# Gated attention's last head: half 0's squares summed inside the chunks, its factor ahead of all of half 1, weight tiles split ahead of half 1's rests

## The chip, the core and the metric

The kernel runs on one core of a Trainium2 chip. TensorE (PE) multiplies, VectorE (DVE) and ScalarE (ACT) work on whole columns, GpSimd (Pool) splits weights, SyncE (SP) issues loads. The metric is the device time of one execution in microseconds, as the median of several runs; lower is better.

## The reference

The program is two network blocks of two layers each over 1024 tokens of width 1024. The part at issue is the first layer of the second block, gated linear attention with four heads, and the projection behind it. What is computed there:

```python
def gla_mixer(h, w_in, w_a2, b_a, o_gain, w_out):
    proj = h @ w_in
    q, k, v, g, a_lr = split(proj)
    log_a = log_sigmoid(a_lr @ w_a2 + b_a) / 16.0
    o = gla_chunked(heads(q) * 128 ** -0.5, heads(k), heads(v), heads(log_a))   # 16 chunks of 64 tokens
    o = rms_norm(o, o_gain)          # over the 256 values of a head
    return (o * silu(g)) @ w_out

def gla_chunked(q, k, v, log_a):     # per head: state S_t = diag(a_t) S_{t-1} + k_t v_t^T ; o_t = q_t S_t
    ...

h = h + gla_mixer(rms_norm(h, norm_mixer[0]), ...)
```

The norm needs, for each token, the sum of squares of a head's 256 outputs; the factor is exp(-0.5 * ln(sum / 256 + eps)).

## The kernel before

Activations lie transposed: 128 features in the partitions, tokens along the columns, and **half** 0 and 1 are token columns 0 to 511 and 512 to 1023. Matrix products are done in three passes of a high and a low part (`hi*hi`, `lo*hi`, `hi*lo`, lines L850 to L852), so every operand has to be split first: high is a rounded copy, low is the rest.

Work is written out by hand, one program per engine, and engines meet at semaphores. Each engine, SP too, takes its own program strictly in the order in which it is written; a wait holds up all that stands behind it on that engine.

*The last head (number 3)* has its outputs in PSUM, two blocks of 128 values (v = 0, 1) by 1024 tokens (`slot(0)`, `slot(1)`). PE makes them in `gla_chunks`, in eight pairs of chunks b = 0 to 7; b = 0 to 3 are half 0. DVE runs the state through the chunks (`states`, 15 steps, L3097), and PE's pair b needs the state up to step 2b. Then, half by half: ACT squares the outputs (`half_squares`, L2142 and L2143), DVE adds the two blocks' squares (`half_squares_added`, L3160), PE sums over the partitions with a matrix of ones (`gla_square_sum`, L1356), ACT makes the factor (`out_half_factor`, Ln and Exp, L2157 and L2158, each with a table load), and DVE scales, gates and splits the outputs (`half_outs`, four operations for each v, L3142 to L3147). These are the column blocks k = 6 and 7 of `y_hi` and `y_lo`, the operand of the output projection. Blocks 0 to 5 are the earlier heads'; they come back from memory as one piece in `y_lo`, ACT rounds them into `y_hi` (`gated_high`), and the **rests** (low parts) are made by Pool for k = 0 to 3 (`gated_low`, two operations each, L705) and by DVE for k = 4 and 5 (`gated_rest`, L3153), each half on its own.

*The projection* (`w_gla_out`) works through eight weight tiles for half 0 (tiles 0 to 7) and the same eight again for half 1 (8 to 15), 24 matmuls each. PE begins tiles 0 and 1 early with k = 0 to 5 (`early_gout`), and comes back to k = 6 and 7 once half 0 of the last head is there. Tiles 2 and on are taken by `out_by_halves`; tile 2 needs the head's PSUM banks, so PE waits first until DVE has read them (`g_go`). Two buffers hold weight tiles. A tile is loaded by SP (L543), split by Pool (`split_tile`: a cast, L646, and four subtractions, L651; tile 2 by `split_parted`, L715 to L724, so that PE can begin at three quarters), used by PE, and the buffer is free again. SP loads tile n + 2 once tile n is split.

*SP's order* here: tiles 0 and 1; the six blocks of `y_lo` (`load_gated`, L571); then `load_early_x`; then tile 2 and the others in turn. `load_early_x` brings 1.5 MB of the residual x and waits for the count of square sums, two for each of four heads:

```python
def load_early_x():
    sp.wait_ge(S("g_ss"), 2 * 4)
    sp.dma_start(xr[:, 0:X_EARLY["gout"] * HALF]...)          # L576
```

*The orders at issue before.* PE: all chunks, sum of half 0, tile 0 (k = 0 to 5), sum of half 1, tile 1 (k = 0 to 5), then k = 6 and 7 of both. ACT: squares of half 0, squares of half 1, factor of half 0, rounding of half 1's blocks, factor of half 1, then the load of the rest of x (L1748, 2.5 MB). DVE: all state steps, addition of half 0, rests of half 0, addition of half 1, `half_outs` of both. Pool: tile 0, half 0's rests, tile 1, half 1's rests, tile 2, tile 3, then tiles 4 to 7 in a loop.

Of the kernel before, what the change touches and what calls it, by code (L numbers as in the profile page):

```python
# [20 lines left out]
T = 1024  # L21
# [96 lines left out]
def build(nc, dram, out):  # L118
# [123 lines left out]
    def slot(s, cols=1024):  # L242
        return ps[:, 2 * s:2 * s + 2, :].rearrange("p a b -> p (a b)")[:, 0:cols]
# [386 lines left out]
    def _(pool):  # L630
# [124 lines left out]
        for name, times, widths in STREAMS:  # L755
            if name == "w_even_in":
                for j, w in enumerate(widths):
                    split_tile(name, 0, j, w, widths, 0)
                    if j % 6 == 5:
                        recurrence(j // 6, j == 5)  # L760
                with pool.Fori(0, times - 1) as i:
                    for j, w in enumerate(widths):
                        split_tile(name, i + 1, j, w, widths, 0)
                        if j % 6 == 5:
                            recurrence(2 * i + 2 + j // 6)
                continue
            if name == "w_gla_in":

                split_tile(name, 0, 0, T, widths, 0)
                split_tile(name, 0, 1, T, widths, 0)  # L770
                split_tile(name, 0, 2, T, widths, 0)
                pool.wait_ge(S("h_ready"), h_base("oout_b", 2))
                whole_h(0, 0, t_f[0], 0)
                split_tile(name, 0, 3, T, widths, 0)
                whole_h(1, 0, t_f[1], 4)
                for n in range(NPAIR):
                    if n in (0, 3, 6):
                        causal(n // 3)
                    split_pair(n)
                causal(3)  # L780
                continue
            if name == "w_fox_in":
                for i in range(times):
                    for j, w in enumerate(widths):
                        split_tile(name, i, j, w, widths, 0)
                        if j == 2 and 1 <= i <= EARLY:
                            results_split((i - 1,))
                continue
            for half in range(passes(name)):
                if name == "w_gla_out" and half == 0:  # L790
                    pool.wait_ge(S("s_used"), again("s_used", 7 * NPAIR))
                    for j, w in enumerate(widths):
                        split_tile(name, 0, j, w, widths, 0)
                        for k in range(4):
                            gated_low(j, k)
                    split_parted(name, 2, T)
                    split_tile(name, 1, 1, T, widths, 0)
                    with pool.Fori(0, times - 2) as i:
                        for j, w in enumerate(widths):
                            split_tile(name, i + 2, j, w, widths, 0)  # L800
                    continue
                if name == "w_fox_out" and half == 0:
                    split_tile(name, 0, 0, T, widths, 0)

                    pool.wait_ge(S("w_used"), first[name] + 2)
                    results_split(range(EARLY, 6))
                    split_tile(name, 0, 1, T, widths, 0)
                    results_split(range(6, KT))
                    with pool.Fori(0, times - 1) as i:
                        for j, w in enumerate(widths):  # L810
                            split_tile(name, i + 1, j, w, widths, 0)
                    continue
                with pool.Fori(0, times) as i:
                    for j, w in enumerate(widths):
                        split_tile(name, i, j, w, widths, half * times * len(widths))
# [5 lines left out]
    def _(pe):  # L821
# [497 lines left out]
        def gla_chunks(i):  # L1319

            pe.wait_ge(S("g_kdt"), i + 1)
            pe.wait_ge(S("g_v"), 3 * i + 1)
            for r in range(4):
                if r >= 2:
                    pe.wait_ge(S("g_st"), 16 * i + 4 * (r - 1) + 1)
                for c in (0, 2, 1, 3):
                    n = 4 * r + c
                    if r == 1 and c < 2:
                        pe.wait_ge(S("g_v"), 3 * i + 2 + c)
                    lo = 64 * (n % 2)  # L1330
                    last = pe.matmul(kv_at(n), kdt[lo:lo + 64, (n // 2) * P:(n // 2 + 1) * P],
                                     vt[lo:lo + 64, (n // 2) * DV:(n // 2 + 1) * DV], start=True, stop=True)
                last.then_inc(S("g_kv"), 1)

                if r == 1:
                    pe.wait_ge(S("g_causal"), 2 * i + 2)
                if r in (1, 3):
                    for b in range(4 * (r // 2), 4 * (r // 2) + 4):
                        pe.wait_ge(S("g_st"), 16 * i + 2 * b + 2)
                        for v in range(2):  # L1340
                            o = slot(v)[:, b * P:(b + 1) * P]
                            pe.matmul(o, vt[:, b * DV + v * P:b * DV + (v + 1) * P], att[:, b * P:(b + 1) * P],
                                      start=True, stop=False)
                            for c in range(2):
                                n = 2 * b + c
                                if n == 0:
                                    continue
                                last = pe.matmul(slot(v)[:, b * P + c * 64:b * P + c * 64 + 64],  # L1348
                                                 st[:, (n % 8) * DV + v * P:(n % 8) * DV + (v + 1) * P],
                                                 qin[:, b * P + c * 64:b * P + c * 64 + 64], start=False, stop=(c == 1))  # L1350
                        last.then_inc(S("g_o"), 1)

        def gla_square_sum(i, b, o):

# [55 lines left out]
                last.then_inc(S("w_early"), 1)  # L1410

        pe.wait_ge(S("g_st"), 16 * 3 + 16)
        gla_square_sum(3, 0, 4)
        early_gout(0, range(6))
        gla_square_sum(3, 1, 5)
        pe.wait_ge(S("s_used"), again("s_used", 7 * NPAIR))
        end(pe)
        early_gout(1, range(6))
        early_gout(0, (6, 7))
        early_gout(1, (6, 7))  # L1420
        pe.wait_ge(S("g_go"), 5)
# [269 lines left out]
    def _(act):  # L1691
# [537 lines left out]
        act.wait_ge(S("yg_loaded"), again("yg_loaded", 16 * 6))  # L2229
        gated_high(0)  # L2230
        half_squares(0)
        half_squares(1)
        out_half_factor(0)
        gated_high(1)
        out_half_factor(1)
        act.wait_ge(S("a2_loaded"), 16 * 5)
# [301 lines left out]
    def _(dve):  # L2538
# [541 lines left out]
            line.sync()  # L3080
            dve.sem_inc(S("g_att"), 1)

        def states(i, between=None):

            if i:
                dve.wait_ge(S("g_vt"), again("g_vt", 3 * i))
            line(dve.memset(st[:, 0:DV], 0.0))
            dve.sem_inc(S("g_st"), 1)
            for n in range(15):
                if n % 4 == 0:  # L3090
                    dve.wait_ge(S("g_kv"), 4 * i + n // 4 + 1)
                if n == 7 and between:
                    between()
                if n + 1 >= 8:
                    if (n + 1) % 2 == 0:
                        dve.wait_ge(S("g_o"), 8 * i + (n + 1 - 8) // 2 + 1)
                STT(out=st[:, ((n + 1) % 8) * DV:((n + 1) % 8 + 1) * DV], in0=st[:, (n % 8) * DV:(n % 8 + 1) * DV],  # L3097
                    scalar=dec[:, n:n + 1], in1=kv_at(n),
                    op0=ALU.mult, op1=ALU.add).then_inc(S("g_st"), 1)
                dve.wait_ge(S("g_st"), 16 * i + n + 2)  # L3100
# [33 lines left out]

            TT_(t_f[out_][:, :], t_f[x][:, :], t_f[y][:, :], ALU.subtract).then_inc(S("t_sum"), 1)

        def half_outs(b):

            c = slice(b * HALF, (b + 1) * HALF)
            dve.wait_ge(S("g_rs"), 4 + b)  # L3140
            for v, y in enumerate(y_last):
                line(STT(out=y[:, c], in0=slot(v)[:, c], scalar=V("o_norm", v), in1=cum[:, c], op0=ALU.mult, op1=ALU.mult))  # L3142
                if b == 1 and v == 1:
                    dve.sem_inc(S("g_go"), 1)
                line(TT_(y[:, c], y[:, c], silu_g[v][b][:, :], ALU.mult))
                line(dve.tensor_copy(hcol(y_hi, b, 6 + v), y[:, c]))
                TT_(hcol(y_lo, b, 6 + v), y[:, c], hcol(y_hi, b, 6 + v).bitcast(F32), ALU.subtract).then_inc(S("g_y"), 1)  # L3147
# [50 lines left out]
        for i in range(1, 4):  # L3198
# [24 lines left out]
                evacuated(gg, 1, 7, silu_g[1][1][:, :])  # L3223
                evacuated(gg, 2, 5, silu_g[0][1][:, :])
            mask_and_copy(i)
            states(i)
            if i < 3:
                squares_added(i)
                evacuated(gg, 0, 5, att[:, 0:HALF])
# [1 line left out]
                outs_scaled(i)  # L3231
                evacuated(gg, 2, 6, att[:, HALF:T])
                sums(gg + 1)
        half_squares_added(0)
        gated_rest(0)
        half_squares_added(1)
        dve.wait_ge(S("g_g0"), 4)
        half_outs(0)
        half_outs(1)
        gated_rest(1)  # L3240
        dve.wait_ge(S("g_y"), 10)
# [378 lines left out]
```

## Time and profile before

| | us |
|---|---|
| median of 3 runs | 2937.58 |
| lowest, highest | 2936.39, 2941.55 |
| profiled execution | 2938.9 |
| its span, first to last instruction | 2937.2 |
| PE busy in the span | 2797.2 (95%) |
| DVE, ACT, Pool busy | 1802.7, 1096.9, 1456.2 |

The page gives each engine's busy time and the chain of work that ended last. The trace gives every instruction with its start, and what ended the idle time ahead of it. The last head's end lies at about 1835 to 1885 us of the span; half 0's projection ends at about 1908.

### The profile page before, as it was taken

The numbers are of one execution on the slowest core, as the hardware profiler recorded it, in microseconds if no ns is written. First come the engines' busy times: TensorE is split into PE (matmuls) and PEld (weight loads), VectorE is DVE, ScalarE is ACT, GpSimd is POOL, SyncE is SP. The second block draws the span as 40 slices with busy tenths as digits, with TensorE's granted clock in tenths as the row PEclk, the third lists the DMA queues.
The fourth block names the chain that finished last, engine by engine and source line by source line (L and its number), as shares of the span: only waits on it lengthen the run. The fifth ranks groups of instructions, "written<-read, shape, count | busy, mean of one in ns | idle before, by whom it ended". The sixth has DMA issues, their size and how long they took to land.

```text
span 2937.2 us, 38647 instructions
## 1 busy us (share of the span) xinstructions
PE 2797.2 (95%) x12918; PEld 2151.7 (73%) x12918; DVE 1802.7 (61%) x2281; ACT 1096.9 (37%) x1473; POOL 1456.2 (50%) x1787
## 2 busy tenths in 40 slices
PE   5999999998999999999989999999999999997997
PEld 3788888866878877787768777777676676774775
DVE  6679998988263612664586444563466666666453
ACT  5344434444120100000234333332466666665232
POOL 1344444457754443545755566777432222223775
PEclk8999999999999999999999999999999999999998
DMA  7522122155421132112331112433311000000433
GB/s 295 183 75 65 61 68 68 61 179 179 136 76 47 41 138 80 37 50 69 129 104 44 37 51 76 147 95 90 117 29 30 29 29 29 29 29 15 162 81 115
DMA packets 98697, 247.61 MB, mean 84 GB/s; under 512 B 7489, under 2 KB 27025, under 8 KB 97809
## 3 DMA queue, kind: packets, MB, share of 16 engines
q1 hardware_dynamic: 68784, 177.30, 19.2%
q10 hardware_dynamic: 29792, 68.73, 6.6%
q8 instruction: 73, 1.20, 0.2%
q14 instruction: 48, 0.39, 0.0%
HBM read 210.35 MB, written 35.65 MB: 84 GB/s over the span
## 4 chain that ended last, share of the span: by engine, by line
PE 74%; DVE 9%; POOL 7%; issue 4%; ACT 3%; DMA 3%; POOLq 0%; ACTq 0%; SPq 0%; DVEq 0%
PE ps L850 19%; PE ps L852 19%; PE ps L851 19%; POOL t_wl L651 4%; PE ps L1505 2%; POOL t_wl L692 2%; PE ps L1542 1%; PE ps L1285 1%; PE ps L1286 1%; PE ps L1287 1%; POOL t_wh L646 1%; DVE ps L2713 1%; DVE t_total L3372 1%; PE ps L1348 1%; DVE t_tmp L2815 1%
## 5 line engine op out<-in xcount | busy, mean ns | idle before, releaser
L850 PE MATMUL ps<-t_h_hi,t_wh 128*128 128x512 f32 x2208 | 896.5, 406 | 27.0 <-POOLq L654 5.6
L646 POOL CAST t_wh<-t_wst 128x1024 fp32r<-128x1024 f32 (+2 forms) x285 | 296.1, 1039 | 1215.5 <-PE ps L852 1102.1
L852 PE MATMUL ps<-t_h_hi,t_wl 128*128 128x512 f32 x2208 | 876.1, 397 | 0.0
L851 PE MATMUL ps<-t_h_lo,t_wh 128*128 128x512 f32 x2208 | 875.5, 396 | 0.0
L651 POOL TENSOR_TENSOR t_wl<-t_wst,t_wh 128x256 fp32r<-128x256 f32 (+2 forms) x1140 | 859.1, 784 | 22.8
L850 PEld LDWEIGHTS ps<-t_h_hi,t_wh 128*128 128x128 f32 x2208 | 416.5, 189 | 164.0 <-issue 45.1
L852 PEld LDWEIGHTS ps<-t_h_hi,t_wl 128*128 128x128 f32 x2208 | 416.3, 189 | 100.6
L851 PEld LDWEIGHTS ps<-t_h_lo,t_wh 128*128 128x128 f32 x2208 | 416.8, 189 | 99.4 <-issue 5.3
L2713 DVE SCALAR_TENSOR_TENSOR ps<-t_upad,t_vec,ps 128x1024 f32<-128x1024 f32 x224 | 275.5, 1284 | 7.1 <-DVE ps L2707 0.9
L850 PE MATMUL ps<-t_y_hi,t_wh 128*128 128x512 f32 x512 | 207.8, 406 | 14.5 <-POOLq L654 9.7
L852 PE MATMUL ps<-t_y_hi,t_wl 128*128 128x512 f32 x512 | 203.2, 397 | 0.0
L851 PE MATMUL ps<-t_y_lo,t_wh 128*128 128x512 f32 x512 | 202.0, 395 | 0.0
L1725 ACT ACTIVATE t_tmp<-t_xr 128x512 f32<-128x512 f32 x96 | 60.8, 633 | 315.4 <-DVE t_xr L2856 149.3
L2368 ACT ACTIVATE t_raw<-ps,t_gates_of,t_key_rs 128x512 f32<-128x512 f32 (+1 forms) x192 | 114.8, 669 | 46.0 <-PE ps L1505 39.6
L3344 DVE TENSOR_TENSOR t_raw<-t_raw,t_v_f 128x512 f32<-128x512 f32 (+1 forms) x192 | 101.1, 582 | 47.9 <-ACT t_v_f L2385 47.9
L850 PEld LDWEIGHTS ps<-t_y_hi,t_wh 128*128 128x128 f32 x512 | 96.7, 189 | 43.6 <-POOLq L654 10.9
L1996 ACT ACTIVATE t_up<-ps 128x512 f32<-128x512 f32 x32 | 19.2, 599 | 277.2 <-DVEq L2942 139.6
L2954 DVE SCALAR_TENSOR_TENSOR t_gs<-ps,t_vec,t_gs 128x1024 f32<-128x1024 f32 x16 | 20.5, 1284 | 161.7 <-PE ps L852 161.7
L852 PEld LDWEIGHTS ps<-t_y_hi,t_wl 128*128 128x128 f32 x512 | 96.7, 189 | 24.6
L851 PEld LDWEIGHTS ps<-t_y_lo,t_wh 128*128 128x128 f32 x512 | 96.9, 189 | 23.9 <-issue 1.2
L3372 DVE TENSOR_TENSOR t_total<-t_total,t_raw 128x512 f32<-128x512 f32 (+3 forms) x160 | 99.1, 651 | 8.4 <-ACT t_raw L2391 3.3
L2391 ACT ACTIVATE t_raw<-t_raw 128x512 f32<-128x512 f32 (+3 forms) x192 | 88.4, 517 | 6.6 <-DVE t_raw L3344 6.5
(411 smaller groups left out, 4470.7 us busy)
## 6 DMA issues: line engine op xcount, KB each, us to landing
t_wst<-w_even_in SPq DMA_DIRECT2D x40, 512.0 KB, 3.6
t_wst<-w_ple SPq DMA_DIRECT2D x64, 320.0 KB, 2.9
t_wst<-w_even_out SPq DMA_DIRECT2D x32, 512.0 KB, 3.6
t_wst<-w_fox_in SPq DMA_DIRECT2D x32, 512.0 KB, 3.6
t_modw<-w_mod SPq DMA_DIRECT2D x6, 2048.0 KB, 16.2
t_xr<-x_d ACTq DMA_DIRECT2D x5, 2048.0 KB, 12.1
t_wst<-w_gla_in SPq DMA_DIRECT2D x40, 256.0 KB, 2.9
t_wst<-w_odd_in_a SPq DMA_DIRECT2D x16, 512.0 KB, 3.6
```

The costliest lines, as they stand in the source:

```text
L646: pool.tensor_copy(wh[b][:, 0:w], wst[b][:, 0:w]).then_inc(S("w_high"), 1)
L651: pool.tensor_tensor(wl[b][:, c], wst[b][:, c], wh[b][:, c].bitcast(F32), ALU.subtract).then_inc(S("w_low"), 1)
L692: pool.tensor_tensor(lo[:, c], src[:, c], hi[:, c].bitcast(F32), ALU.subtract).then_inc(S("s_low"), 1)
L850: pe.matmul(o, w1, x1, start=start and k == 0, stop=False)
L851: pe.matmul(o, w1, x2, start=False, stop=False)
L852: last = pe.matmul(o, w2, x1, start=False, stop=stop and k == kts - 1)
L1725: A(sq_half(t), xh(*divmod(t, 8)), ACT.Square).then_inc(S("half_sq"), 1)
L2368: A(raw[i][hh][:, 0:n], bank(2 * S_SET[i] + hh, 0, n), ACT.Identity, bias=gates_of[:, 2 * b + hh:2 * b + hh + 1], scale=key_rs[:, 2 * b + ...
L2391: A(raw[i][hh][:, 0:n], raw[i][hh][:, 0:n], ACT.Exp).then_inc(S("f_exp"), 1)
L2713: line.go(STT(out=o, in0=s, scalar=w, in1=acc[a] if o is acc[a] else by_half(acc[a]), op0=ALU.mult, op1=ALU.add))
L3344: TT_(raw[i][hh][:, 0:n], raw[i][hh][:, 0:n], top_all(hh)[:, t0:HALF], ALU.subtract).then_inc(S("f_sub"), 1)
L3372: TT_(total[hh][:, t0:HALF], total[hh][:, t0:HALF], raw[i][hh][:, 0:n], ALU.add).then_inc(S("f_ac"), 1)
```

## The change

Four engines' programs are written in another order in this one place. No operation is added or removed, and SP's program is not touched.

- DVE adds half 0's squares ahead of the 14th state step (n = 13), and half 1's between the two blocks of half 0's `half_outs`.
- PE sums half 0's squares inside the chunks, behind b = 5, and half 1's behind tile 1's early blocks. The new wait there is for state step 12 of the head (`g_st`), since the sum's PSUM bank held chunk products that those steps read, beside that for the addition.
- ACT makes half 0's factor ahead of half 1's squares.
- Pool splits tiles 2 and 3 directly behind tile 1, and half 1's rests stand one column block at a time ahead of tiles 4, 5, 6 and 7 (written out, no loop).

```diff
@@ Pool
-                    for j, w in enumerate(widths):
-                        split_tile(name, 0, j, w, widths, 0)
-                        for k in range(4):
-                            gated_low(j, k)
+                    split_tile(name, 0, 0, T, widths, 0)
+                    for k in range(4):
+                        gated_low(0, k)
+                    split_tile(name, 0, 1, T, widths, 0)
                     split_parted(name, 2, T)
                     split_tile(name, 1, 1, T, widths, 0)
-                    with pool.Fori(0, times - 2) as i:
-                        for j, w in enumerate(widths):
-                            split_tile(name, i + 2, j, w, widths, 0)
+                    for k in range(4):
+                        gated_low(1, k)
+                        split_tile(name, 2 + k // 2, k % 2, T, widths, 0)
...
@@ PE, gla_chunks
                         last.then_inc(S("g_o"), 1)
+                        if i == 3 and b == 5:
+                            pe.wait_ge(S("g_st"), 16 * 3 + 13)
+                            gla_square_sum(3, 0, 4)
...
@@ PE, behind the heads
         pe.wait_ge(S("g_st"), 16 * 3 + 16)
-        gla_square_sum(3, 0, 4)
         early_gout(0, range(6))
-        gla_square_sum(3, 1, 5)
         pe.wait_ge(S("s_used"), again("s_used", 7 * NPAIR))
         end(pe)
         early_gout(1, range(6))
+        gla_square_sum(3, 1, 5)
         early_gout(0, (6, 7))
         early_gout(1, (6, 7))
...
@@ ACT
         half_squares(0)
+        out_half_factor(0)
         half_squares(1)
-        out_half_factor(0)
         gated_high(1)
...
@@ DVE, states
+                if n == 13 and late:
+                    late()
...
@@ DVE, half_outs
             for v, y in enumerate(y_last):
+                if v == 1 and between:
+                    between()
...
@@ DVE, behind the heads
-            states(i)
+            states(i, late=(lambda: half_squares_added(0)) if i == 3 else None)
...
-        half_squares_added(0)
         gated_rest(0)
-        half_squares_added(1)
         dve.wait_ge(S("g_g0"), 4)
-        half_outs(0)
+        half_outs(0, lambda: half_squares_added(1))
```

How instructions stand on PE around half 1's square sum, before (`t_wh_52` and `t_wl_54` are buffer 1, tile 0; `t_wh_51` and `t_wl_53` are buffer 0, tile 1):

```order
L850 MATMUL ps<-t_y_hi,t_wh_52 128x512
L851 MATMUL ps<-t_y_lo,t_wh_52 128x512
L852 MATMUL ps<-t_y_hi,t_wl_54 128x512
L1356 MATMUL ps<-t_osq,t_vec 128x512
L850 MATMUL ps<-t_y_hi,t_wh_51 128x512
L851 MATMUL ps<-t_y_lo,t_wh_51 128x512
L852 MATMUL ps<-t_y_hi,t_wl_53 128x512
```

The same place on PE now (the sum's line is now L1359):

```order
L850 MATMUL ps<-t_y_hi,t_wh_51 128x512
L851 MATMUL ps<-t_y_lo,t_wh_51 128x512
L852 MATMUL ps<-t_y_hi,t_wl_53 128x512
L1359 MATMUL ps<-t_osq,t_vec 128x512
L850 MATMUL ps<-t_y_hi,t_wh_52 128x512
L851 MATMUL ps<-t_y_lo,t_wh_52 128x512
L852 MATMUL ps<-t_y_hi,t_wl_54 128x512
```

The sum stood behind tile 0's early blocks and ahead of tile 1's; it now stands behind both, 18 matmuls on, and ahead of k = 6 of tile 0.

Pool from the split of tile 1 on, before (buffers as above; `t_wst` is the loaded tile):

```order
L646 CAST t_wh_51<-t_wst_49 128x1024
L651 TENSOR_TENSOR t_wl_53<-t_wst_49,t_wh_51 128x256 x4
L705 TENSOR_TENSOR t_y_lo<-t_y_lo,t_y_hi 128x256 x8
L715 CAST t_wh_52<-t_wst_50 128x768
L719 TENSOR_TENSOR t_wl_54<-t_wst_50,t_wh_52 128x256 x3
L722 CAST t_wh_52<-t_wst_50 128x256
L724 TENSOR_TENSOR t_wl_54<-t_wst_50,t_wh_52 128x256
L646 CAST t_wh_51<-t_wst_49 128x1024
L651 TENSOR_TENSOR t_wl_53<-t_wst_49,t_wh_51 128x256 x4
```

Pool from the split of tile 1 on, now:

```order
L646 CAST t_wh_51<-t_wst_49 128x1024
L651 TENSOR_TENSOR t_wl_53<-t_wst_49,t_wh_51 128x256 x4
L715 CAST t_wh_52<-t_wst_50 128x768
L719 TENSOR_TENSOR t_wl_54<-t_wst_50,t_wh_52 128x256 x3
L722 CAST t_wh_52<-t_wst_50 128x256
L724 TENSOR_TENSOR t_wl_54<-t_wst_50,t_wh_52 128x256
L646 CAST t_wh_51<-t_wst_49 128x1024
L651 TENSOR_TENSOR t_wl_53<-t_wst_49,t_wh_51 128x256 x4
L705 TENSOR_TENSOR t_y_lo<-t_y_lo,t_y_hi 128x256 x2
L646 CAST t_wh_52<-t_wst_50 128x1024
L651 TENSOR_TENSOR t_wl_54<-t_wst_50,t_wh_52 128x256 x4
L705 TENSOR_TENSOR t_y_lo<-t_y_lo,t_y_hi 128x256 x2
```

The eight subtractions of half 1's rests (L705) left the place between tiles 1 and 2, and stand in pairs behind tile 3 and between the later tiles.

## Rows read from the trace of the kernel before

**Rows 1.** The page: busy time, share of the span, instructions of each engine.

```profile
PE 2797.2 (95%) x12918; PEld 2151.7 (73%) x12918; DVE 1802.7 (61%) x2281; ACT 1096.9 (37%) x1473; POOL 1456.2 (50%) x1787
```

**Rows 2.** Timeline of PE: start, duration, operation, count; in brackets idle time before, releaser.

```profile
1847.12 0.44 PE L1342 MATMUL ps<-t_att,t_vt 128*128 128x128 f32 x2
...
1862.99 0.50 PE L850 MATMUL ps<-t_y_hi,t_wh 128*128 128x512 f32 x1 [2.15 <-DVE t_y_lo L3147]
...
1868.57 0.47 PE L850 MATMUL ps<-t_y_hi,t_wh 128*128 128x512 f32 x1 [1.91 <-POOL t_wl L719]
...
1875.15 0.50 PE L850 MATMUL ps<-t_y_hi,t_wh 128*128 128x512 f32 x1 [0.74 <-POOLq L654]
...
1881.68 0.47 PE L850 MATMUL ps<-t_y_hi,t_wh 128*128 128x512 f32 x1 [0.66 <-POOLq L654]
```

**Rows 3.** Chain of waits, 1850 to 1885 us: start, duration, what.

```profile
1855.09 0.87 PE ps L1356 x2
...
1855.97 0.40 SPq L576
...
1856.76 7.59 DMA t_wst<-w_gla_out
...
1864.39 1.09 POOL t_wh L715
...
1865.55 2.87 POOL t_wl L719 x3
...
1869.04 1.07 POOL t_wl L724
...
1870.33 6.97 DMA t_wst<-w_gla_out
...
1877.55 1.04 POOL t_wh L646
```

**Rows 4.** DMA issues, 1790 to 1960 us: count, size each, median us to landing.

```profile
t_wst<-w_gla_out SPq DMA_DIRECT2D x16, 512.0 KB, 3.9
```

**Rows 5.** Timeline of Pool, half 1's rests and the split of a later tile.

```profile
1855.77 7.76 POOL L705 TENSOR_TENSOR t_y_lo<-t_y_lo,t_y_hi 128x256 fp32r<-128x256 f32 x8 [2.63 <-ACT t_y_hi L2163]
...
1893.30 1.04 POOL L646 CAST t_wh<-t_wst 128x1024 fp32r<-128x1024 f32 x1 [1.64 <-PE ps L852]
1894.42 2.83 POOL L651 TENSOR_TENSOR t_wl<-t_wst,t_wh 128x256 fp32r<-128x256 f32 x4
```

**Rows 6.** Timeline of DVE, 1840 to 1875 us.

```profile
1843.63 3.58 DVE L3097 SCALAR_TENSOR_TENSOR t_st<-t_st,t_dec,ps 128x256 f32<-128x256 f32 x7 [3.05 <-PE ps L1331]
1847.25 0.87 DVE L3160 TENSOR_TENSOR t_osq<-t_osq 128x512 f32<-128x512 f32 x1
1848.04 2.65 DVE L3153 TENSOR_TENSOR t_y_lo<-t_y_lo,t_y_hi 128x512 fp32r<-128x512 f32 x2
...
1855.28 0.75 DVE L3142 SCALAR_TENSOR_TENSOR t_y_last<-ps,t_vec,t_cum 128x512 f32<-128x512 f32 x1 [2.74 <-ACT t_cum L2158]
...
1862.86 0.74 DVE L3142 SCALAR_TENSOR_TENSOR t_y_last<-ps,t_vec,t_cum 128x512 f32<-128x512 f32 x1
```

**Rows 7.** Timeline of ACT, 1840 to 1875 us.

```profile
1845.06 0.60 ACT L2143 ACTIVATE t_osq<-ps 128x512 f32<-128x512 f32 x1
...
1859.61 0.69 ACT L2157 ACTIVATE t_cum<-ps,t_eps 128x512 f32<-128x512 f32 x1
...
1861.61 0.63 ACT L2158 ACTIVATE t_cum<-t_cum 128x512 f32<-128x512 f32 x1
...
1869.60 0.93 ACTq L1748 DMA_DIRECT2D t_xr<-x_d  x2
```

**Rows 8.** PE by stretch: us, busy (instructions), granted clock, DMA share, GB/s.

```profile
668.30:672.50 4.20, 4.14 (x11) 0.59 0.83 280
672.50:676.50 4.00, 4.00 (x18) 1.00 0.90 275
1863.50:1866.50 3.00, 3.00 (x8) 0.53 0.39 158
```

More of the change, by code:

```diff
@@ L3081, in mask_and_copy, with states @@
             dve.sem_inc(S("g_att"), 1)
-        def states(i, between=None):
+        def states(i, between=None, late=None):
             if i:
@@ L3135, in whole_sum, with half_outs @@
             TT_(t_f[out_][:, :], t_f[x][:, :], t_f[y][:, :], ALU.subtract).then_inc(S("t_sum"), 1)
-        def half_outs(b):
+        def half_outs(b, between=None):
             c = slice(b * HALF, (b + 1) * HALF)
```

## The prediction

> **What bounds the kernel now.** I read the page first: TensorE (PE) is busy for 95% of the span [rows 1], so a change pays only where PE is kept waiting, and costs only where it makes PE wait. Then PE's timeline around the last head, from 1847 to 1882 us. It shows four waits [rows 2]: 2.15 us for DVE's last low part of half 0 (`t_y_lo`, L3147), 1.91 us for Pool's split of weight tile 2 (L719), and 0.74 and 0.66 us for the splits of tiles 3 and 4 (L654). Together 5.46 us, 0.19% of the span. That is nearly all that could be won here. About 0.2% (5.9 us) is also what a measurement of this kernel can tell from no change.
>
> Third, the chain of waits over the same stretch [rows 3], which says who keeps PE waiting. It does not run through half 0's factor at all. It runs from PE's second square sum (L1356 at 1855.09) to SP's L576 (the early x transfer, 1855.97), through SP's next issue, tile 2's weights (1856.76, 7.59 us), Pool's cast and split of tile 2 (L715 to L724, until 1870.11), tile 4's weights (1870.33, 6.97 us) and Pool again (1877.55) to PE. The reason stands in the code: SP issues in order, `load_early_x` waits for the count of square sums to reach 8, and the loads of tiles 2 and 3 stand behind it in that queue. The eighth sum is half 1's. So the question to ask of the change is first what it does to that sum, and only then what it does to half 0.
>
> **Part 1: half 0's sum and factor come earlier.** DVE's addition of half 0's squares now stands before the 14th of the 15 state steps. Seven steps take 3.58 us from 1843.63 [rows 6], so five are through at 1846.19. ACT's squares are done at 1845.66 [rows 7]; no wait. The addition takes 0.87, to 1847.06. PE reaches the inserted sum at 1847.12 [rows 2], so PE should not stall; if Pool beside it stretched the addition as it stretched its own work at 1855.77 (0.97 to 0.71, part 3), it would take 1.2 and PE would stall 0.4. I take 0. The sum itself costs what it did (one matmul more inside the chunks, one fewer after). ACT then needs 2.63 us from the start of Ln (1859.61) to the end of Exp (1861.61 + 0.63) [rows 7], so half 0's factor is there at about 1848.1 + 2.65 = 1850.75 instead of 1855.2. DVE is ready just then: the last state step ends 0.87 later than 1847.21, at 1848.1, and the two rests take 2.65 [rows 6]. Half 0's two column blocks take 3.79 us each (1855.28 to 1862.86 [rows 6] is two), and half 1's addition, now between them, 0.9 to 1.2. Half 0 is finished at about 1859.4 instead of 1862.9. PE gets to its use only after tile 1 and the second sum, at 1861.2 at the earliest. The 2.15 us wait is gone. If the Ln table load were also caught behind the factor's wait, 1.28 us would be added to this and still fit.
>
> **Part 2: the second sum comes later.** On PE it now stands behind all six early column blocks of tile 1: 18 matmuls. Tile 2's 24 take 5.84 us (1868.57 to 1875.15 less the 0.74 of waiting [rows 2]), so 18 take 4.4; with what the moved sum saves in between I take 4.3. SP's L576 moves from 1855.97 to 1860.3, and with it everything that stands behind it on SP: the early x transfer and the loads of tiles 2 and 3. Nothing is moved on SP itself. With 7.59 us for the transfer as before (the same three transfers are in flight and nothing else is), tile 2's weights land at 1868.7, not 1864.39. Half 1's factor is not hurt by it: 1860.3 + 2.63 = 1862.9, and DVE started on half 1 at 1862.86 before [rows 6]. So PE would be free to take tile 2 at about 1866.7 as before, but has no weights. That wait is the new one: from the end of the early blocks, 1863.2, on.
>
> **Part 3: Pool.** Half 1's rests (eight subtractions, 7.76 us at 1855.77 [rows 5]) leave the place before tile 2 and stand in pairs before the splits of tiles 4 to 7. Where they stood they cost nothing (Pool then waited for tile 2's weights anyway), and taking them out gains nothing, since the weights are what is late. Freed of DVE, Pool's cast and three quarters of tile 2 take 3.3 us (1.09 and three at 0.71, the quarter of L651 at 1894.42 [rows 5]) to the 4.03 of before [rows 3]. I take 3.5: PE starts tile 2 at 1872.3, 3.7 later than 1868.57. Tile 2 is whole at about 1873.9, tile 3 3.95 + 0.2 later (1.04 and 2.83 with gaps [rows 5]), at 1878.0. PE needs it at 1872.3 + 5.84 = 1878.1; the 0.74 is gone. Tile 4: its transfer is issued at 1874.1 and takes 3.9 (the median of these loads [rows 4]) to 6.97 (beside ACT's x transfer [rows 3]). That x transfer starts when it did, at 1869.60 [rows 7], so it has 4.5 us less left to do: I take landing at 1878 to 1879. Pool is through tile 3 and the first pair of rests (2 x 0.71) at 1879.4, and splits tile 4 by 1883.4. PE ends tile 3 at 1883.7. The 0.66 is gone too. Tile 4 begins at 1883.8 instead of 1881.68: **+2.1**. Had its transfer the full 6.97, it would be 1885.3, +3.6.
>
> Tiles 5 to 7: Pool waited 1.64 us per tile for PE [rows 5], and a pair of rests takes 1.42. Hidden, with 0.2 to spare. At the price beside DVE (7.76/8 = 0.97 each, 1.94 a pair) it would be 0.3 per tile, 0.9 in all; the quarters of L651 there already run beside DVE's work on the tile before at 0.71, so I take 0.
>
> **Part 4: the clock.** PE now idles in one piece from about 1863.2 to 1872.3, 9 us. In the stretch after the 2.15 us wait the granted clock was 0.53 [rows 8] (it cost nothing then, since Pool was later). After a wait of 4.64 us at 668.3 the mean granted clock was 0.59 over the next 4.2 us: 0.41 x 4.2 = 1.7 us of work lost. After the 1.91 us wait tile 2's 24 matmuls took the 5.84, the full pace: nothing lost. Ends: 0 and 3.4 (twice the nearest row, as the idle time is twice as long). I take **+1.6**, by the 4.64 row. It falls on tile 2, so it also covers whatever Pool is late by on tiles 4 to 7.
>
> The Trainium skill's TensorE: Matmul & The Clock Gate (HAM oscillation) says that waits between groups of matmuls throttle TensorE, so that the next group starts cold at half the rate, for a loss of half the throttled time. That speaks against merging short waits into a long one. The 0.59 row agrees; by it the term is the same 1.6.
>
> **Sum.** 3.7 (tile 2 later) - 0.74 - 0.66 (waits that vanish) - 0.2 (tile 2's tail) + 1.6 (clock) = **+3.7 us**. After tile 4 the order of work is the same on every engine but for the pairs of rests, so I carry it to the end unchanged. The profiled execution is 2938.9 us (span 2937.2 and 1.7 around it), 1.3 above the median of the three runs; on the median, 2937.58 + 3.7 = 2941.3.
>
> **Rivals.** (a) *Slower by more, by the clock*: the low clock lasts for all of tile 2 instead of 4 us. At 0.59 the 668.3 row has 11 matmuls in 4.2 us, the 4.0 us behind it have 18 at full clock [rows 8]: 0.38 and 0.22 each, 0.16 lost at a clock 0.41 down, so 0.195 at the half level (1.2 GHz), and 24 of these lose 4.7 instead of 1.6: +2.1 + 4.7 = +6.8, 2944.4. It decides for "slower" from some 7.6 us of low clock on. For: the idle time is twice that of any row I have in dense work. Against: the 668.3 row, where PE was back at full clock within 4.2 us while working densely. (b) *Tile 2 lands soon*: without the early x transfer ahead of it, tile 2's load would take the usual 3.9 and land at 1865.0; Pool has its quarters at 1868.3, PE starts as before, tile 3 is in time, and only tile 4 is late by its own transfer: about -1.2, 2936.4. Against: the same three transfers shared the queue before and took 7.59. The Trainium skill's DMA: Bandwidth & Descriptors (Queues, rings and completion order) says that each DMA engine takes a queue's descriptors in ring order; by that rule tile 2 cannot pass the x transfer, and the 7.59 agrees. (c) *All of the waits go*, the aim one would read from the edit, PE running on from 1863 into tile 2: -5.5, 2932.1. It needs tile 2's weights by 1860, before SP may even issue them. (d) *Half 0's factor does not come early*, because DVE's addition or ACT's squares are later than I make them by over 2 us: the 2.15 wait returns, but inside the longer wait for tile 2: the time stays 2941.3.
>
> **Chances.** The forecast, with (d) in it, 0.70; (a) 0.12; (b) 0.13; (c) 0.03; 0.02 for Pool being the bound of tiles 4 to 7 on top of a late tile 4 (+5). The run times of before lie 5 us apart, so a part of the forecast's upper edge falls over 5.9. Faster 0.04, same 0.81, slower 0.15. The range reaches down to near (b) and up to (a): 2936.8 to 2944.4.
>
> **What would show it.** Right: SP's L576 at about 1860.3 right behind the second sum; PE with no wait for `t_y_lo` but one wait of 8 to 10 us that ends on L719 at about 1872; a granted clock near 0.5 after it; no waits at tiles 3 and 4; Pool's pairs at about 0.7 per operation. Wrong: tile 2's weights landing before 1867, or PE idle under 5 us in all between 1847 and 1884 (then it is (b) or (c)); or a clock near 0.5 past 1877 (then (a)).

## The result, and the profile after

| | before | after |
|---|---|---|
| median, us | 2938.45 (20 runs) | 2943.05 (20 runs) |
| lowest, highest | 2936.39, 2944.18 | 2940.07, 2947.87 |
| ratio (95% interval) | 1 | 1.0016 (1.0010 to 1.0022) |
| span of the profiled execution | 2937.2 | 2939.4 |

By the ratio the change costs 4.7 us (2.9 to 6.5); the medians differ by 4.6. It is slower, clear of zero, though the middle lies under the 0.2% (5.9 us) that the prediction took as the least that can be told from no change. The forecast was +3.7 us.

Spans of single executions hold other differences too: here the second execution came to the last head 3.5 us earlier (DVE's last seven state steps begin at 1840.10, before at 1843.63 [rows 6]). So from here on both are put on a common clock: "anchor + x" is x us after the start of those seven steps (the expectations below call it "after state step 8"). DVE's timeline of the changed kernel shows them, five and two, with half 0's addition between them:

```profile
1840.10 2.55 DVE L3101 SCALAR_TENSOR_TENSOR t_st<-t_st,t_dec,ps 128x256 f32<-128x256 f32 x5 [3.05 <-PE ps L1331]
1842.68 0.71 DVE L3166 TENSOR_TENSOR t_osq<-t_osq 128x512 f32<-128x512 f32 x1
1843.31 0.99 DVE L3101 SCALAR_TENSOR_TENSOR t_st<-t_st,t_dec,ps 128x256 f32<-128x256 f32 x2
```

Up to tile 2 the chain of waits of the changed kernel (start, duration, what) has the same members as that of before [rows 3]; behind it, it stays on PE, and tile 4's load is no longer in it:

```profile
1855.75 0.87 PE ps L1359 x2
1856.64 0.40 SPq L576
1857.42 7.50 DMA t_wst<-w_gla_out
1864.96 0.99 POOL t_wh L715
1866.03 2.43 POOL t_wl L719 x3
```

SP's L576 stands at anchor + 12.3 before and at + 16.5 now, right behind half 1's square sum, and tile 2's weights land 4.1 later. The timeline of PE on the changed kernel (start, duration, operation; in brackets the idle time before and what ended it) shows both sums and what became of the four waits of [rows 2]:

```profile
1843.59 1.08 PE L1359 MATMUL ps<-t_osq,t_vec 128*128 128x512 f32 x2
1855.59 1.02 PE L1359 MATMUL ps<-t_osq,t_vec 128*128 128x512 f32 x2
1868.59 0.76 PE L850 MATMUL ps<-t_y_hi,t_wh 128*128 128x512 f32 x1 [9.18 <-POOL t_wl L719]
1869.15 0.63 PE L851 MATMUL ps<-t_y_lo,t_wh 128*128 128x512 f32 x1
...
1872.46 0.40 PE L850 MATMUL ps<-t_y_hi,t_wh 128*128 128x512 f32 x1
1872.70 0.40 PE L851 MATMUL ps<-t_y_lo,t_wh 128*128 128x512 f32 x1
...
1881.58 0.39 PE L850 MATMUL ps<-t_y_hi,t_wh 128*128 128x512 f32 x1
```

Half 0's sum inside the chunks has no wait ahead of it. The waits of 2.15, 0.74 and 0.66 us are gone; in place of the four stands one, of 9.18 us, and behind it PE's first matmuls start 0.43 apart, later ones 0.23. The row at 1881.58 is the start of tile 4, without a wait. In numbers from the anchor: tile 2 starts at + 28.49 (before + 24.94), tile 4 at + 41.48 (before + 38.05).

To read the whole stage, one event behind it is used below: DVE's addition of tile 8's product to the residual, since PE runs without a wait from tile 4's start to there in both kernels. It starts at anchor + 67.18 before and + 70.52 after: the stage grew by 3.34 us in these two executions. These are the timelines of DVE at that event, of before

```profile
1910.81 0.69 DVE L2854 TENSOR_TENSOR t_xr<-ps,t_xr 128x512 f32<-128x512 f32 x1 [4.29 <-PE ps L852]
```

and of after, on its own clock:

```profile
1910.62 0.69 DVE L2856 TENSOR_TENSOR t_xr<-ps,t_xr 128x512 f32<-128x512 f32 x1 [4.29 <-PE ps L852]
```

### The profile page after: what moved, and what is told of

The parts are those of the page before. It is cut to its first block, busy times and chain, and to the rows that moved or that the text cites. A ratio compares the mean times of both kernels' runs of the same rounds, so it can differ in the third digit from the quotient of the medians.

```text
span 2939.4 us, 38630 instructions
## 1 busy us (share of the span) xinstructions
PE 2796.0 (95%) x12918; PEld 2150.0 (73%) x12918; DVE 1801.5 (61%) x2281; ACT 1097.4 (37%) x1473; POOL 1454.5 (49%) x1787
## 4 chain that ended last, share of the span: by engine, by line
PE 73%; DVE 10%; POOL 8%; issue 4%; ACT 3%; DMA 2%; POOLq 0%; ACTq 0%; SPq 0%; DVEq 0%
PE ps L850 19%; PE ps L852 19%; PE ps L851 19%; POOL t_wl L651 4%; PE ps L1507 2%; POOL t_wl L692 2%; PE ps L1544 1%; POOL t_wh L646 1%; DVE ps L2715 1%; PE ps L1285 1%; PE ps L1287 1%; PE ps L1286 1%; DVE t_total L3376 1%; PE ps L1348 1%; DMA t_ctxr<-ctxT 1%
## 5 line engine op out<-in xcount | busy, mean ns | idle before, releaser
L1998 ACT ACTIVATE t_up<-ps 128x512 f32<-128x512 f32 x32 | 19.2, 600 | 277.2 <-DVEq L2944 139.6
```

## The experiments

The theory: half 1's sum was moved behind 18 more matmuls, SP's in-order queue holds tile 2's load behind that sum, and PE waits for the load; on top of that the clock is low behind a long wait. Rivals: Pool's new order costs the time; the early sum of half 0 costs it; or something outside of the stage does. The eight kernels ran on two chips, the first four on one and the last four on the other, each beside the kernel before (medians 2938.79 and 2938.58).

| kernel | ratio to before (95%) | tile 2 at anchor + | stage, anchor + |
|---|---|---|---|
| before | 1 | 24.9 | 67.18 |
| after | 1.0016 (1.0010 to 1.0022) | 28.5 | 70.52 |
| e1: after, half 1's sum put back | 1.0002 (0.9993 to 1.0011) | 26.3 | 68.39 |
| e2: after, tiles 2 and 3 loaded first | 1.0004 (0.9995 to 1.0013) | 24.2 | 66.75 |
| e3: both | 0.9985 (0.9976 to 0.9994) | no wait | 60.26 |
| e4: after, Pool's order put back | 1.0018 (1.0009 to 1.0027) | 28.6 | 71.43 |
| e5: before, only half 1's sum moved | 1.0016 (1.0007 to 1.0025) | 28.5 | 71.48 |
| e6: before, tiles 2 and 3 loaded first | 1.0001 (0.9993 to 1.0010) | 24.0 | 65.82 |
| e7: after, PE kept busy in the wait | 1.0012 (1.0002 to 1.0022) | 28.6 | 68.95 |
| e8: e3, Pool's order put back | 0.9994 (0.9985 to 1.0003) | 22.6 | 64.30 |

"Stage" is worked out from DVE's timeline of one profiled execution each; the ratios are from five rounds each.

**The sum alone (e5).** The kernel before, with one line moved:

```diff
         early_gout(0, range(6))
-        gla_square_sum(3, 1, 5)
...
         early_gout(1, range(6))
+        gla_square_sum(3, 1, 5)
         early_gout(0, (6, 7))
```

> The kernel before with one part of the change alone: PE sums half 1's squares behind tile 1's early blocks. Queue theory: this alone makes the loss. SP's L576 4.2 us later, tile 2's weights too, one long wait of PE that ends on Pool's split of tile 2 (L719) about 28.5 us after state step 8, low clock behind it: 2941 to 2944, as the changed kernel. If the loss needs Pool's or ACT's new order as well: 2938 to 2940.

It is as slow as the whole change: median 2942.99, stage + 4.3. Its PE timeline still has the 2.13 us wait of before, and behind it the long one:

```profile
1856.22 1.02 PE L1356 MATMUL ps<-t_osq,t_vec 128*128 128x512 f32 x2
1860.07 0.50 PE L850 MATMUL ps<-t_y_hi,t_wh 128*128 128x512 f32 x1 [2.13 <-DVE t_y_lo L3147]
1869.22 0.77 PE L850 MATMUL ps<-t_y_hi,t_wh 128*128 128x512 f32 x1 [6.08 <-POOL t_wl L719]
```

Its chain of waits names the same carrier:

```profile
1857.27 0.40 SPq L576
1858.05 7.47 DMA t_wst<-w_gla_out
```

So the moved sum makes the loss by itself. Half 0's earlier factor, which the change also brings, takes the 2.13 away and hands it to the next wait: 2.13 + 6.08 here, with slow matmuls between them, 9.18 in the changed kernel, and tile 2 at the same 28.5.

**Pool's order (e4).** The changed kernel with Pool's program of before:

```diff
-                    split_tile(name, 0, 0, T, widths, 0)
-                    for k in range(4):
-                        gated_low(0, k)
-                    split_tile(name, 0, 1, T, widths, 0)
+                    for j, w in enumerate(widths):
+                        split_tile(name, 0, j, w, widths, 0)
+                        for k in range(4):
+                            gated_low(j, k)
                     split_parted(name, 2, T)
...
```

> The changed kernel with Pool's order undone alone: half 1's rests between the splits of tiles 1 and 2 again, tiles 4 to 7 in a loop. Queue theory: Pool waits 15 us for tile 2's weights there, so the rests cost and gain nothing: 2943, within 1 us of the changed kernel, tile 2 still started about 28.5 us after state step 8. Pool theory: the loss goes with it, 2939 to 2940.

Median 2944.18. Tile 2 begins at the same place, behind the same wait (PE's timeline):

```profile
1874.17 0.77 PE L850 MATMUL ps<-t_y_hi,t_wh 128*128 128x512 f32 x1 [9.19 <-POOL t_wl L719]
```

The Pool rival falls. What Pool does matters only when the weights are there (e8, below).

**The sum put back (e1).** The changed kernel with half 1's sum again between the early blocks of tiles 0 and 1.

```diff
         early_gout(0, range(6))
+        gla_square_sum(3, 1, 5)
...
         early_gout(1, range(6))
-        gla_square_sum(3, 1, 5)
```

> The changed kernel with one part undone: PE sums half 1's squares behind tile 0's early blocks again, as before the change; all else as changed. Queue theory (SP holds tile 2's load behind the early x transfer, which waits for that sum): SP's L576 comes 12.3 us after DVE's state step 8 instead of 16.5, tile 2's weights land 4.1 us earlier, PE starts tile 2 about 24.2 us after that step (before 24.9, changed 28.5), with one wait of 4 to 5 us and 1 to 2 us of low clock behind it. The time is 2937 to 2939, about 4 to 5 below the changed kernel. Pool theory (half 1's rests between the splits of tiles 4 to 7 are the loss): stays at about 2943.

Most of the loss is gone (2939.34), but not all that was expected: L576 stands at anchor + 14.0, not + 12.3, and tile 2 starts at + 26.3, not + 24.2. PE's timeline:

```profile
1844.49 1.10 PE L1359 MATMUL ps<-t_osq,t_vec 128*128 128x512 f32 x2 [1.28 <-DVE t_osq L3166]
1852.42 1.12 PE L1359 MATMUL ps<-t_osq,t_vec 128*128 128x512 f32 x2
1865.86 0.76 PE L850 MATMUL ps<-t_y_hi,t_wh 128*128 128x512 f32 x1 [5.32 <-POOL t_wl L719]
```

The sum inside the chunks did stall here, by 1.28 us. ACT rounds half 0's blocks ahead of its squares, and in this execution they came late (ACT's timeline):

```profile
1838.93 3.23 ACT L2165 ACTIVATE t_y_hi<-t_y_lo 128x512 fp32r<-128x512 f32 x6 [3.36 <-DMA t_y_lo<-y_d]
```

That is anchor - 0.6; in the profile of after it was anchor - 2.1, and there was no stall, though SP issued these blocks at anchor - 13.0 in both. The seven executions with this sum agree: where ACT began between anchor - 3.15 and - 1.96 (after, e2, e3, e4, e7) DVE's addition waited for nothing, and where it began at - 1.08 (e8) and - 0.64 (e1) PE stalled by 0.83 and 1.28. So the stall comes and goes with the time of a transfer. (e2 shows another of 0.20, behind an addition that itself took 1.13, against 0.71 in after.)

Of the 1.7 by which L576 missed + 12.3, little is left beside this stall: half 1's addition, now behind half 0's first column block, ends at 1852.36, just ahead of the sum at 1852.42, about 0.1 later than the matmuls ahead of it would allow. The two parts of the change are tied: putting the sum back takes the loss away, but the 2.15 us that half 0's earlier factor freed are not won. Tile 2's weights still hang on half 1's sum, with L576 at + 12.3 at best, and PE waits for them instead.

**The queue put right (e2, e6, e3).** The other way to free tile 2's load is SP's own order:

```diff
                     load_gated()
+                    for j, w in enumerate(widths):
+                        load_tile(name, 1, j, sum(widths[:j]), w, widths)
                     load_early_x()
-                    with sp.Fori(0, times - 1) as i:
+                    with sp.Fori(0, times - 2) as i:
                         for j, w in enumerate(widths):
-                            load_tile(name, i + 1, j, sum(widths[:j]), w, widths)
+                            load_tile(name, i + 2, j, sum(widths[:j]), w, widths)
```

The changed kernel with it:

> The changed kernel, with SP issuing the loads of tiles 2 and 3 ahead of the early x transfer, so that they no longer wait for the square sum; all else as changed. Queue theory: Pool has tile 2 split before PE wants it, PE's long wait shrinks from 9.2 to about 3 us and ends on DVE's last read of the head's PSUM (g_go), some 22.6 us after state step 8 instead of 28.5. Time 2935 to 2937, about 2.5 below the kernel before. If the queue is not the cause: 2943 as the changed kernel.

Median 2938.99: the loss is gone, the expected gain is not there. PE has a wait of 4.52 us (some 3 were expected), and it has a new end, the PSUM banks of the head, freed by DVE's `half_outs` of half 1:

```profile
1862.91 0.79 PE L852 MATMUL ps<-t_y_hi,t_wh 128*128 128x512 f32 x1 [4.52 <-DVEq L3152]
```

That end hangs on half 1's factor, and so on the late sum; and DVE is slower here than in the changed kernel, while Pool splits tile 3 beside it. DVE's timeline of e2:

```profile
1859.09 1.06 DVE L3153 TENSOR_TENSOR t_y_last<-t_y_last,t_piece 128x512 f32<-128x512 f32 x1
1860.18 0.83 DVE L3154 CAST t_y_hi<-t_y_last 128x512 fp32r<-128x512 f32 x1
1861.05 1.09 DVE L3155 TENSOR_TENSOR t_y_lo<-t_y_last,t_y_hi 128x512 fp32r<-128x512 f32 x1
```

The same three take 0.69, 0.43 and 0.69 in the changed kernel, where Pool idles. The kernel before with the SP edit alone:

> The kernel before, with SP issuing the loads of tiles 2 and 3 ahead of the early x transfer. Queue theory: tile 2 no longer waits for its weights but for Pool, which makes half 1's rests first: PE starts tile 2 about 24 us after state step 8 (before 24.9), the waits at tiles 3 and 4 (0.74 and 0.66) go: about 2 below the kernel before, 2935.5 to 2937.5. If the loads were hidden anyway: no difference.

It gains 1.4 in the stage and nothing that the runs can tell (2938.25). Its loads come early and tile 2 starts at + 24.0, as expected, but of the waits at tiles 3 and 4 only the one at tile 4 went. PE keeps three:

```profile
1860.77 0.58 PE L852 MATMUL ps<-t_y_hi,t_wh 128*128 128x512 f32 x1 [2.15 <-DVE t_y_lo L3149]
1865.40 0.49 PE L852 MATMUL ps<-t_y_hi,t_wh 128*128 128x512 f32 x1 [0.72 <-DVEq L3146]
1872.39 0.50 PE L852 MATMUL ps<-t_y_hi,t_wh 128*128 128x512 f32 x1 [1.12 <-POOLq L656]
```

The first two end on DVE: half 0's last low part, and the reading of the head's PSUM banks ahead of tile 2 (Pool's part for tile 2 is done within 0.1 us of it). The third, at tile 3, ends on Pool, whose eight rests (7.76 us, as in [rows 5]) stand ahead of both splits.

And e1's and e2's edits together, in the changed kernel:

> The changed kernel with both edits: half 1's sum back behind tile 0's early blocks, and SP loading tiles 2 and 3 ahead of the early x transfer. Queue theory: with weights there and half 1's factor 4 us earlier, nothing is left to wait for: PE runs from the early blocks into tile 2 at about 19.6 us after state step 8, no wait over 1 us, full clock; about 7 below the kernel before, 2931 to 2932.5. If something else holds PE (tile 4's load beside the x transfers, Pool's pairs of rests), a wait at tile 3 or 4 shows and the time is 2934 or more.

This is the version that beats both: 2935.28, by the ratio 4.4 us under the kernel before (1.8 to 7.0; the medians differ by 3.5). That is less than the 7 that were expected, though PE does in this stage what was expected of it. From 1842 to 1885 PE has no wait over 0.3 us:

```profile
1846.92 1.10 PE L1361 MATMUL ps<-t_osq,t_vec 128*128 128x512 f32 x2
...
1854.72 1.02 PE L1361 MATMUL ps<-t_osq,t_vec 128*128 128x512 f32 x2
...
1868.61 0.50 PE L852 MATMUL ps<-t_y_hi,t_wh 128*128 128x512 f32 x1 [0.26 <-POOLq L656]
```

SP issues both tiles ahead of the early x transfer, tile 2 at 1839.87 and tile 3 in the first of these rows:

```profile
1851.59 0.33 SPq L543 DMA_DIRECT2D t_wst<-w_gla_out  x1
1855.77 0.40 SPq L576 DMA_DIRECT2D t_xr<-x_d  x1
```

The stage shrank by 6.9, as much as the four waits of [rows 2] (5.46 together) and some low clock behind them; the runs show 4.4, with 6.9 just inside the interval. Part of the gap may be that this execution was a lucky one: ACT had the blocks of `y_lo` at anchor - 3.1 here, against - 0.6 in e1 and - 1.1 in e8, where the sum inside the chunks stalled. Part may lie far from the stage: the stretch around 2700, which no edit touches, ran at a lower clock than in the profile of before (last section). Neither was measured apart.

**Pool's order, with the loads early (e8).** e3 with Pool's program of before (e4's lines).

> The kernel with both edits (sum of half 1 early, loads of tiles 2 and 3 ahead of the early x transfer), and Pool's old order: half 1's rests between tiles 1 and 2. Queue theory: with the loads early, Pool's place for the rests decides: they take about 5.5 to 7.8 us ahead of tile 2's split, PE waits about 4 us for L719, at 23 to 24 us after state step 8: 2935 to 2937, some 4 to 5 above the same kernel with Pool's new order. If Pool's new order is worth nothing: the same as that.

Median 2936.77, stage 4.0 longer than e3's. Pool's timeline shows the rests again in the way, and PE waits 1.03 and 1.06 for the splits of tiles 2 and 3:

```profile
1852.47 7.58 POOL L707 TENSOR_TENSOR t_y_lo<-t_y_lo,t_y_hi 128x256 fp32r<-128x256 f32 x8 [0.18 <-POOL t_wl L653]
```

The other 1.8 are stalls of PE at the two sums, for DVE's additions (0.83 and 0.94). The first is the late `y_lo` again, which Pool's order does not touch; the second comes from that and from DVE's operations beside Pool. So by one execution of each, Pool's new order is worth some 2 to 3 us in this stage, but only once its weights are there; the difference of the medians (1.5, from two chips) is too small for these runs to tell from none.

**The clock (e7).** The changed kernel, with PE given nine more matmuls of full precision (two records each in the trace) in the long wait; their product is not used:

```diff
         early_gout(1, (6, 7))
+        pe.wait_ge(S("g_rs"), 5)
+        for q in range(9):
+            pe.matmul(bank(5), ones, vec[:, 0:HALF], start=True, stop=True)
         pe.wait_ge(S("g_go"), 5)
```

> The changed kernel with nine extra matmuls of 512 columns in single passes of full precision on PE, in the long wait ahead of tile 2, from half 1's factor on; their result goes to a bank that nobody reads. Clock theory: PE is at full clock when tile 2 begins, its first 9 matmuls are 0.23 apart instead of 0.43, and the changed kernel gains the 1.6 to 1.8 us that the low clock took: about 2941.3. If the low clock is not on the path (Pool would be late for tiles 3 and 4 anyway): 2943.

Tile 2 starts at the same place (anchor + 28.6), but now at full pace. PE's timeline of e7:

```profile
1863.79 7.99 PE L1425 MATMUL ps<-t_vec 128*128 128x512 f32 x18
1873.05 0.47 PE L850 MATMUL ps<-t_y_hi,t_wh 128*128 128x512 f32 x1 [1.26 <-POOL t_wl L719]
1873.36 0.40 PE L851 MATMUL ps<-t_y_lo,t_wh 128*128 128x512 f32 x1
```

The stage is 1.57 shorter than that of after. The medians (2941.45, where 2941.3 was expected, to 2943.05, not timed side by side) point the same way without settling it.

After, e4, e5 and e7 all start tile 2 within 0.13 us of each other from the anchor, and from there to the end of the stage PE waits in none of them, so what differs behind it is the clock. The first 6 us from tile 2's start (us, PE busy (instructions), granted clock, DMA share, GB/s), in after, e4, e5 and e7:

```profile
1868.50:1874.50 6.00, 5.91 (x18) 0.68 1.04 398
1874.20:1880.20 6.00, 6.00 (x15) 0.54 1.03 389
1869.20:1875.20 6.00, 5.98 (x14) 0.51 1.03 392
1873.00:1879.00 6.00, 5.95 (x26) 1.00 1.04 397
```

The same by stretch (us, PE busy (instructions), PEld, DVE, ACT, Pool, granted clock, DMA share, GB/s) for the changed kernel:

```profile
1868.45:1872.40 3.95, 3.81 (x9) 3.07 (x10) 1.50 (x3) 0.63 (x1) 3.50 (x6) 0.51 1.04 394
1872.40:1876.40 4.00, 4.00 (x18) 3.22 (x18) 0.23 (x1) 0.00 (x0) 2.94 (x6) 1.00 0.89 317
```

Nine matmuls took 3.87 us (1868.59 to 1872.46) instead of the 2.1 that nine take later: 1.8 lost. In e4 and e5 the timeline of PE shows 13 and 14 such matmuls in 5.6 and 6.0 us, by the same working 2.6 and 2.7 lost; their stages are 0.9 and 1.0 longer than that of after. e7 lost next to nothing.

## Why the prediction was right, and where it was off

**Parts 1 and 2, the path.** Right. Half 0's factor was ready early and PE's wait for `t_y_lo` went. SP's L576 moved by 4.2 (predicted 4.3), the transfer behind it took 7.50 (7.59), and half 1's own factor was not hurt: DVE began half 1 at anchor + 19.2, as forecast (1862.9, anchor + 19.3). What the working did not see: the sum inside the chunks costs nothing only while the blocks of `y_lo` come back in time. "I take 0", with 0.4 as its other end, held in the profile of after, but e1 shows 1.28 and e8 0.83. To that extent the 0 was luck.

**Part 3, Pool.** Right. Tile 2 began 3.55 later (predicted 3.7), the waits at tiles 3 and 4 went, and the pairs of rests are hidden. Pool's timeline of after:

```profile
1873.98 1.43 POOL L705 TENSOR_TENSOR t_y_lo<-t_y_lo,t_y_hi 128x256 fp32r<-128x256 f32 x2 [0.18 <-POOL t_wl L651]
1876.30 1.04 POOL L646 CAST t_wh<-t_wst 128x1024 fp32r<-128x1024 f32 x1 [0.88 <-PE ps L852]
...
1880.44 1.44 POOL L705 TENSOR_TENSOR t_y_lo<-t_y_lo,t_y_hi 128x256 fp32r<-128x256 f32 x2 [0.18 <-POOL t_wl L651]
1881.90 1.04 POOL L646 CAST t_wh<-t_wst 128x1024 fp32r<-128x1024 f32 x1
```

From cast to cast it takes 5.60 us with a pair of rests (1.44), and PE takes 5.61 for a tile (24 at 0.234). In e7, where PE is ahead, Pool takes 5.50. So some 0.1 is to spare, where the working had 0.2, and nothing is lost. Tile 4's transfer, for which the working took landing times, set nothing: Pool's cast of that tile (1876.30) waited 0.88 us for PE to be through tile 2.

**Part 4, the clock: the term that was mis-sized.** 1.6 was taken from one row. Executions with the same start of tile 2 gave 1.8 (after), 2.6 (e4) and 2.7 (e5, behind two waits). The bounds, 0 and 3.4, held; the middle was too low. That the 1.8 came so near to it is in part luck. "The full pace: nothing lost" was a misreading, too: tile 2 took 5.84 before, where 24 matmuls at 0.234 take 5.6. The sum takes this 0.2 back as "tile 2's tail", so it does not show in the total.

**The sum.** In the profile of after: 3.55 - 0.74 - 0.66 + 1.28 = 3.43, where 1.28 is the 1.8 less what tiles 2 and 3 of before had themselves lost behind their waits (13.11 us from tile 2's start to tile 4's in before, of it 1.40 waits; 12.99 in after); the working had 1.6 - 0.2 = 1.4 in its place. Tile 4 is 3.43 later, the stage 3.34. With the clock of e4 or e5 it is 4.3. The runs say 4.7 (2.9 to 6.5), so the stage carries it, and the rest, 0.4 to 1.4, is inside the interval and stays open. Of the distance from 2941.3 to 2943.05, 0.9 is the base: the median of before was 2937.58 in three runs and 2938.45 in twenty.

**The rivals.** (b) and (c) fell: tile 2 landed 4.1 later, not sooner. (a) was not reached: PE was back at full pace within tile 2 in every profile, though in e5 only behind 14 of its 24 matmuls. The sign that the prediction set for (a), a low clock past 1877 (anchor + 33.4), was not seen in after (+ 32.4), but e4 (+ 34.2) and e5 (+ 34.5) are past it. So (a) was nearer than the changed kernel's own profile tells. (d) did not occur.

## What to carry to other kernels

When an edit moves an instruction that raises a count, look on every queue for what waits on that count, and what stands behind the waiter: here one matmul, moved 18 places, held a weight load on a queue that the edit does not touch, and cost some 4 us. Taking one of several waits away gains nothing where the next one's end is fixed elsewhere. That waits joined into one cost more by the clock, as the prediction took it, is not shown: behind 9.18 us in one piece 1.8 were lost, behind 9.19 in another execution 2.6, and behind 2.13 and 6.08 in two pieces 2.7. The repair took the sum's place, the order of loads and Pool's order together: with any two of the three (e1, e2, e8) the runs can't be told from the kernel before, and the stage was 4 to 8 us longer than with all.

## What the hardware showed that was not expected

- The low clock behind a wait is not a fixed price. After waits that end at the same place PE worked 3.9, 5.6 and 6.0 us at the low level (1.2 GHz of 2.4; granted clock 0.68, 0.54 and 0.51 over the first 6 us) before it rose. What sets which of them comes was not tried.
- Some of DVE's operations are much slower while Pool works beside it: e2's cast of 512 columns took 0.83 against 0.43, the two tensor-tensor operations around it 1.06 and 1.09 against 0.69. The operation that reads the head's outputs from PSUM took 0.74 to 0.75 in both.
- A stretch of some 55 us near 2700, the same work in all kernels, ran at a granted clock of 0.88 in some profiles and 0.81 in others. By stretch (columns as above), before:

```profile
2670.00:2725.00 55.00, 37.77 (x163) 22.84 (x163) 42.02 (x73) 27.71 (x51) 19.35 (x20) 0.88 0.18 61
```

and after, at the same place in the work:

```profile
2670.00:2725.00 55.00, 37.55 (x155) 22.27 (x156) 41.44 (x73) 27.24 (x50) 18.80 (x18) 0.81 0.17 56
```

PE has several waits of 2.9 to 4.6 us there. The two executions drift apart by about 1.9 us in it, so most of the 2.2 between the profiled spans is not the change: with a gain of 3.5 ahead of the stage and a loss of 3.34 in it, the spans would be level. The profiles of e5, e6 and e7 have 0.88 there and no such drift; e1, e2, e3, e4 and e8 lost about 2 as after did. What decides it was not tried.
